# Normed rows transposed behind the fourth and sixth weight block, output projection begun with seven of its eight terms

### What is the reference?

```python
mod = (jax.nn.silu(c) @ w_ada + b_ada)[:, None, :]
sh1, sc1, gt1, sh2, sc2, gt2 = jnp.split(mod, 6, axis=-1)
u = rms_norm(x, g_pre_mix) * (1 + sc1) + sh1
proj = u @ w_in                       # 1024 -> z 2048 | xBC 4096 | dt 32 | pool 1024 | gates 2048
z, xbc, dt_raw, p, gates = jnp.split(proj, [SPLIT_Z, SPLIT_XBC, SPLIT_DT, SPLIT_POOL], axis=-1)
xbc_c, conv_state = causal_dwconv(conv_hist, xbc, conv_w, conv_b)   # 4 taps
...
mix = (gate_ssd * y_ssd + gate_pool * y_pool) @ w_o                 # 1024 x 1024
x = x + gt1 * rms_norm(mix, g_post_mix)
v = rms_norm(x, g_pre_mlp) * (1 + sc2) + sh2
hdn = jnp.square(jax.nn.relu(v @ w_up))
x = x + gt2 * rms_norm(hdn @ w_down, g_post_mlp)
```

### What was edited?

On the tensor engine, the first row group's output projection (two products of eight terms, one for each half of the columns) starts with terms 0 to 6 of both products once seven column groups of `VT` are there, and adds term 7 once the eighth is. The transposes of normed rows 0 and 1 move from behind weight block n = 2 (a z block) to behind n = 3 (an xBC block), those of rows 2 and 3 from behind n = 3 to behind n = 5 (a z block). On VectorE, the evictions of 0 and 1 and the scaling of 2 and 3 move from behind n = 2 to behind the convolution of n = 3, and the evictions of 2 and 3 from behind n = 3 to behind n = 5.

```diff
             W2 = [weights(), weights()]
+            pe.wait_ge(S["mix"], at("mix", T, 6))
+            nt, bs = t.subs[0], []
+            for ob in range(2):
+                bs.append(bank_for(("wo", T, 0, ob), ("res1", T, 0, ob)))
+                for kc in range(7):
+                    e.matmul(bs[ob][0:nt, 0:512], lhsT=VT[:, kc, 0:nt], rhs=W2[ob][:, kc, :], start=(kc == 0), stop=False)
             pe.wait_ge(S["mix"], at("mix", T, 7))
+            for ob in range(2):
+                e.matmul(bs[ob][0:nt, 0:512], lhsT=VT[:, 7, 0:nt], rhs=W2[ob][:, 7, :], start=False, stop=True).then_inc(
+                    S["wo"], mark("wo", T, 0, ob))
             for j, nt in enumerate(t.subs):
                 for ob in range(2):
+                    if j == 0:
+                        continue
                     b = bank_for(("wo", T, j, ob), ("res1", T, j, ob))
...
-                if t is not None and n in (2, 3):
-                    for j in (2 * n - 4, 2 * n - 3):
+                if t is not None and n in (3, 5):
+                    for j in (n - 3, n - 2):
                         if j < len(t.subs):
                             norm_transposes(t, j, "n2t", "xn2")
...
-                if t is not None and n == 2:
+                if t is not None and n == 3:
                     for j in (0, 1):
                         if j < len(t.subs):
                             norm2_evict(t, j)
                         if j + 2 < len(t.subs):
                             norm_scale(t, j + 2, "xn2")
-                if t is not None and n == 3:
+                if t is not None and n == 5:
                     for j in (2, 3):
                         if j < len(t.subs):
                             norm2_evict(t, j)
```

### What did one profiled run look like?

How to read it: one execution, slowest core, us unless ns; L and a number is a source line. 1 busy time by engine, 2 the same in 40 slices (tenths; PEclk the granted TensorE clock), 3 DMA queues, 4 the chain that set the end, 5 groups by cost and what they waited for, 6 DMA issues and landing times.

```text
span 3197.8 us, 58877 instructions; the slowest of 8 cores (3174.5 to 3197.8 us)
## 1 busy us (share of the span) xinstructions
PE 2780.2 (87%) x16995; PEld 1415.0 (44%) x17294; DVE 1752.4 (55%) x3953; ACT 1575.8 (49%) x4272; POOL 1175.5 (37%) x1613
## 2 busy tenths in 40 slices
PE   3764789999999999999999999999999999987953
PEld 2342344554455445544455345544554445533431
DVE  4555357742875377644874386536774386425221
ACT  2453336752676346653675266633665266524321
POOL 1044430655045511554054513562155504551220
PEclk9965799999999999999999999999999999998976
DMA  9977666985533544335533553354433534266566
GB/s 182 220 165 202 182 212 171 220 223 191 185 131 130 192 149 154 137 127 190 180 118 132 197 171 127 128 175 160 167 132 131 192 132 135 98 239 224 189 212 244
DMA packets 89352, 547.36 MB, mean 171 GB/s; under 512 B 10992, under 2 KB 11248, under 8 KB 35392
## 3 DMA queue, kind: packets, MB, share of 16 engines
q1 hardware_dynamic: 81952, 492.66, 44.5%
q0 software_dynamic: 7088, 50.92, 10.2%
HBM read 514.42 MB, written 80.57 MB: 186 GB/s over the span
## 4 chain that ended last, share of the span: by engine, by line
PE 64%; DMA 13%; DVE 8%; issue 7%; ACT 6%; POOL 1%; SPq 0%; DVEq 0%; ACTq 0%; POOLq 0%
PE psf L403 41%; PE psf L550 14%; DMA yp<-s_xb 2%; DMA s_wsl<-wb_gat 2%; ACT s_junk L676 2%; PE psf L599 2%; PE psf L601 2%; DMA s_wsl<-wb_so 1%; ACT s_E L891 1%; PE psf L497 1%; DMA s_wsl<-w_z 1%; DMA s_wsl<-w_xbc 1%; DMA wb_xbc<-s_wsl 1%; DMA s_wsl<-w_ada 1%; PE psf L622 1%
## 5 line engine op out<-in xcount | busy, mean ns | idle before, releaser
L403 PE MATMUL psf<-s_uT,s_wsl 128*128 128x512 bf16 (+1 forms) x3950 | 818.8, 362 | 95.5 <-DMA s_wsl<-wb_gat 32.1
L403 PEld LDWEIGHTS psf<-s_uT,s_wsl 128*128 128x128 bf16 x4032 | 367.0, 100 | 530.2 <-issue 137.3
L550 PE MATMUL psf<-s_wsl,s_HD 128*128 128x512 bf16 (+1 forms) x2037 | 487.3, 381 | 17.4 <-DMA s_wsl<-wb_dn 12.6
L403 PE MATMUL psf<-s_VT,s_wsl 128*128 128x512 bf16 (+1 forms) x2227 | 474.7, 355 | 17.4 <-DMA s_wsl<-wb_up 9.4
L891 ACT ACTIVATE s_E<-psf,s_da 128x128 f32<-128x128 f32 (+1 forms) x1056 | 298.5, 365 | 268.6 <-PE psf L601 267.5
L1432 POOL TENSOR_TENSOR s_zs_all<-s_ybf,s_zs_all 128x256 bf16<-128x256 bf16 (+1 forms) x264 | 184.7, 699 | 608.9 <-DVE s_ybf L1221 608.8
L1413 POOL TENSOR_TENSOR s_xg<-s_xs_all,s_wts 128x256 bf16<-128x256 bf16 (+1 forms) x264 | 166.5, 631 | 655.3 <-DVE s_wts L1189 654.9
L1202 DVE TENSOR_TENSOR s_Mg<-s_E,psf 128x512 bf16<-128x512 f32 (+1 forms) x264 | 177.0, 671 | 333.1 <-ACT s_E L891 332.8
L754 ACT ACTIVATE s_HD<-psf,s_colp 128x512 f32<-128x512 f32 (+1 forms) x288 | 207.3, 734 | 218.2 <-PE psf L403 191.7
L550 PEld LDWEIGHTS psf<-s_wsl,s_HD 128*128 128x128 bf16 (+1 forms) x2112 | 199.9, 98 | 217.8 <-issue 20.0
L403 PEld LDWEIGHTS psf<-s_VT,s_wsl 128*128 128x128 bf16 x2304 | 200.8, 98 | 207.1 <-issue 13.9
(11 more groups left out here) (164 smaller groups left out, 4182.8 us busy)
## 6 DMA issues: line engine op xcount, KB each, us to landing
s_wsl<-wb_xbc SPq DMA_DIRECT2D x64, 1024.0 KB, 6.2
s_wsl<-wb_up SPq DMA_DIRECT2D x64, 1024.0 KB, 5.9
s_wsl<-wb_dn SPq DMA_DIRECT2D x64, 1024.0 KB, 5.3
s_wsl<-wb_so SPq DMA_DIRECT2D x36, 1024.0 KB, 7.6
s_xb<-xp SPq DMA_DIRECT2D x64, 512.0 KB, 4.5
s_wsl<-wb_z SPq DMA_DIRECT2D x32, 1024.0 KB, 5.7
s_wsl<-wb_gat SPq DMA_DIRECT2D x32, 1024.0 KB, 7.5
x_scr<-s_xb SPq DMA_DIRECT2D x32, 512.0 KB, 7.5
```

The lines of the kernel that those rows point to most:

```text
L403: inst = e.matmul(out, lhsT=l, rhs=r, start=(i == 0), stop=(i == n - 1))
L550: inst = e.matmul(bank[j][0:nt, 0:512], lhsT=HD_[:, fc, o:o + nt], rhs=state["W"][:, kk, :], start=(fc == 0), stop=(fc == 31))
```

### How fast was the old version?

| what | value |
|---|---|
| median of 3 executions | 3200.41 us (3197.88 to 3478.06) |
| the profiled execution | 3198.86 us, span of its slowest core 3197.8 us |
| spans of the 8 cores | 3174.5 to 3197.8 us |
| granted tensor-engine clock | 0.944 to 0.947 of full speed |
| PE busy | 2780.2 us, 87% |
| DVE busy | 1752.4 us, 55% |
| ACT busy | 1575.8 us, 49% |
| POOL busy | 1175.5 us, 37% |
| chain that ended last | PE 64%, DMA 13%, DVE 8%, issue 7%, ACT 6%, POOL 1% |

### What was expected?

The prediction took the tensor engine, busy 87% of the span, as the bound. Its gains of 22 us (output projection) and 6 us (transposes) summed to 28 us, less 3 us for late weight loads: 3175 us, range 3158 to 3192 us.

### What happened to the run time?

Faster: a run takes 1.1% less time than it did.

| | before | after |
|---|---|---|
| median | 3203.12 us (4 runs) | 3165.98 us (4 runs, 3163.85 to 3170.94) |
| profiled execution | 3198.86 us, span 3197.8 us | 3168.0 us, span 3167.0 us |
| spans of the 8 cores | 3174.5 to 3197.8 us | 3138.3 to 3167.0 us |
| ratio, 95% interval | | 0.9893 [0.988, 0.9906] |

The kernel became 1.1% faster, 34 us by the ratio. Some executions were disturbed (one of before took 3478.06 us); the ratios leave such runs out.

What follows compares the result with a forecast made beforehand.

Steps and rivals of the forecast that it cites:

- First term: At the output projection, the wait for the last column group of VT goes nearly whole: about 22 us over eight prompt tiles.
- Second term: At the transposes: of 4.3 us, 3.5 come back as bank waits; 0.8 us a tile stay, 6 us over eight steps.
- The discount of 3 us for late weights: Weight loads that arrive late once the tensor engine runs sooner: 3 us taken off the gain.
- The way to the other side: New bank waits grow beyond the 4.3 us at the transposes and weight waits swallow the rest: 3206 us.

### Why was the prediction right, and which term was too small?

The prediction was 3175 us in a range of 3158 to 3192 us, from two removed pauses of the tensor engine worth 28 us, less 3 us for late weights. Measured were 3165.98 us, a ratio of 0.9893 [0.988, 0.9906], 34 us less than before. The direction and the waits held; the gain was larger than the sum, because a cost of the pauses was left out, and two sizes in idle time missed in opposite directions.

**The main cause.** The change takes idle time out of the tensor engine, which is busy 87% of the span: two pauses per tile (2.75 us before the output projection, 4.4 us in the mean at the transposes of normed rows) became one of 2.75 us before the seventh weight block of the next tile's input projections and a short one, 0.36 us in the fourth tile, inside the fourth. Only the first tile keeps a wait at the output projection. Over seven tiles, as the mean of eight cores, the passage from the SSD output projection to the dt projection fell from 1019.1 to 986.3 us; the idle time in it fell by 25.2 us, and the time lost to a lower tensor-engine clock by 11.3 us (length times one minus the granted clock, of which about 1.4 us fell on idle time and is counted twice).

**First term: the output projection begins early, 22 us. The mechanism was right; that the number fits is partly luck.** Fourteen matmuls of 0.22 us cover 2.75 us. With this part alone the last matmul ended 22.0 us earlier. But over seven tiles only 13.8 us of idle time went, where seven times 2.75 us are 19.3. The first tile kept a wait at this place on every core, 1.3 to 2.95 us in the changed kernel, for weights or for the last column group. And the next pause grew from 4.39 to 4.84 us a tile, since VectorE's scaling, which ends it, did not come forward by as much as the tensor engine. The passages became 18.8 us shorter all the same, since fewer matmuls ran slow, and 3.2 us were gained outside them. Put on top of the moved transposes the early terms gained more: with the transposes one block later still, they made 26.0 us of difference (3176.74 against 3150.76 us).

**Second term: of 4.3 us at the transposes 3.5 come back as bank waits, 0.8 us a tile stay. The mechanism was right, what stayed was sized too small.** The waits came back where they were forecast: 2.75 us at the seventh block, released by the convolution of the fifth, and 0.27 us at the transposes of row groups 2 and 3, 3.0 us in all. The 0.36 us inside the fourth block was not forecast, and it stands only where the early terms are in as well. With the transposes alone the passages became 10.2 us shorter, where the term gives 5.6 us for seven tiles; 10.3 us of idle time went. One reading behind the term was off: the 9.2 us that VectorE was said to take for the convolution of a block hold a wait of 0.95 us for ScalarE, and the changed kernel's fifth block takes it 8.2 us. Together the two terms forecast 7 times (2.75 + 0.8), or 24.9 us, of idle time in seven tiles, and 25.2 us were measured; but the transposes gave 10.3 us where 5.6 were forecast, and the early terms on top of them 14.8 us where 19.3 were, so this agreement is luck.

**The step that was missing: a pause was priced by its idle time alone.** Behind most pauses of this length the tensor engine's granted clock falls to half: 64 matmuls of one form took 15.66 us right behind a pause of 2.75 us and 13.98 us elsewhere, and a window of 4 us behind such a pause had a granted clock of 0.60 with 12 matmuls in it, the next 0.97 with 19. So such a pause of 2.75 us costs 4.4 us, and in one tile, where the 64 matmuls took 16.87 us, it cost 5.6 us. The kernel before had two such pauses a tile and lost 23.0 us to the clock over seven tiles; the changed one has one and lost 11.7 us. The transposes moved alone leave two pauses of 2.75 us a tile, the early terms alone leave one that is longer than before, 4.84 us, and each saves only 2.3 or 1.2 us of this column, both together 11.3 us. That is why the parts alone (10.2 and 18.8 us) fall short of the whole (32.8 us). The longer the pause, the more was lost: over seven tiles and eight cores the clock column holds nothing behind 56 pauses of 1.47 us, 1.3 us each behind those of 2.78 us at the output projection, 1.6 us behind those of 2.75 us for a bank, 2.0 us behind those of 4.39 us and 2.8 us behind those of 4.84 us. The cleanest comparison is a pair of kernels that differ by one wait of 2.75 us per tile: it cost 22.3 us over seven passages, with 15.0 us more idle and 7.7 us more in the clock column. The Trainium skill, "TensorE: Matmul & The Clock Gate", Part 1, says that the clock has the two levels of 1.2 and 2.4 GHz, that the low one is the default and that activity releases it. The trace agrees: the granted clock, which is recorded at full and half only in these passages, is 0.60 in the mean of the window behind the pause and 0.97 in the next 4 us, with matmuls running without a gap.

**The discount of 3 us for late weights: about right.** Between the passages the tensor engine waited 25.6 us for transfers before, and 29.1 us in one trace of the changed kernel and 27.4 us in another. These stretches as a whole took 1433.6 us before, and 1437.5 and 1434.7 us after.

**The way to the other side,** bank waits beyond 4.3 us and weight waits for the rest, did not happen. But the bound that it names is real: VectorE's order of work. With the transposes and evictions moved one block further, the wait of 2.75 us before the seventh block was gone and 2.04 us of it stood inside and right behind the ninth, so most of that idle time was pushed on and not removed. The time fell all the same, to 3150.76 us (0.9843 [0.9825, 0.986]), because two pauses of 1.47 and 0.57 us drew no slow stretch behind them: the clock loss fell to 0.8 us. The Trainium skill, "Perfetto Trace Analysis", Optimization Strategy, reads the same gap repeated on the engine that should be busy as a possible lack of SBUF or PSUM buffers for the next tile. The trace agrees in so far as the engine waited for a bank, 2.75 us in nearly every tile; and the order on VectorE, with eight banks as before, was enough to take the gap from the seventh block.

**Left open:** why the half-clock stretch follows some pauses near 2.75 us and not others was not tried. Before the output projection it followed 42 of 55 in the kernel before, and 40 of 55 in the kernel with the transposes later and the projection whole; behind the pause at the transposes it followed all 56 before.

### What carries over to other kernels?

Price a pause of the tensor engine by its idle time and by how slowly the matmuls behind it run: compare the length of equal groups behind the pause and elsewhere. When a wait can't be removed, try to split it, since here 2.75 us in one piece cost 4.4 us in most tiles, and two pieces of 1.47 and 0.57 us cost 2.0 us. Where work moves from one place in an engine's queue to another, walk that queue through the rotation of the banks: that gave the new wait's place, and its size within half a microsecond. And check the size of each part on its own: a sum that fits can hide two misses.

### What did the runs show that was not expected?

Two changes that each remove a pause were not additive: 18.8 and 10.2 us alone, 32.8 us together, with the surplus in the clock column (1.2 and 2.3 against 11.3 us). And the kernel that lost next to nothing to the clock still waits, only in short pieces: 21.9 us of idle time in seven passages and 0.8 us lost to the clock.
